# Feed-forward gate and up: one 512-wide product per high weight part, the two column halves added afterwards, high parts kept by ScalarE

## The chip, the cores and the metric

The kernel runs on one core of a Trainium2 chip (trn2). The time is device microseconds of that core. TensorE (PE in the profile, its weight loads PEld) multiplies into eight PSUM banks, VectorE (DVE) and ScalarE (ACT) read the banks, SyncE (SP) issues the weight loads. The engines meet only through semaphores.

## The reference

Two stacks of blocks over 256 tokens of width 1024. What the change touches is the feed-forward part of the second stack, which runs four times (two layers, one before and one after the mixer):

```
def swiglu(x, w_gate, w_up, w_down):
    return (jax.nn.silu(x @ w_gate) * (x @ w_up)) @ w_down
...
        h = swiglu(rms_norm_2(x, ng[0]), ffn_w_gate[l, 0], ffn_w_up[l, 0], ffn_w_down[l, 0])
        x = x + 0.5 * rms_norm_2(h, ng[1])
```

`w_gate` and `w_up` are 1024 by 2816, `w_down` is 2816 by 1024, all in float32.

## The kernel before

Every matrix product with weights is done with split operands. A weight w becomes a high part (w rounded to the reduced type that the profile calls fp32r) and a low part (w minus the high part); the activations are split in the same way. A product is then three: high by high, high by low, low by high.

In `ffn` the hidden width 2816 is cut into 22 chunks of 128. The weight tile of a chunk (1024 by 256: 128 columns of gate beside 128 of up) comes by two DMAs into a ring of four slots. Products are numbered m = 0 to 43, gate and up of chunk f being m = 2f and 2f+1. Each takes one bank (m modulo 8), 128 hidden features by 256 tokens, and 24 matmuls of 256 columns: for each of the 8 row blocks c the three of L3594 to L3596. A product waits until its bank is free and until its tile is split.

VectorE walks the chunks in a fixed order. For chunk f it scales the gate with the norm factors (L3617), multiplies the gate, which ScalarE has bent by Silu (L3607), with up (L3629), then splits a weight tile with `split_next` (a copy, L454, and a subtraction, L457, each 128 by 2048), then splits the hidden columns (copy L3634, subtraction L3637). There are two buffers for high parts, so the tile split in chunk f is that of chunk f+2, and it can start once TensorE has finished chunk f. ScalarE has one Silu per chunk and nothing else.

The norm factors are spread over the partitions by one small product (L783 in `scale_tensor`, after m = 1, into the unused second half of bank 0) and copied out by ScalarE (L754); the first L3617 waits for that. After `ffn`'s chunks, `land` multiplies the hidden columns with `w_down` (L902 to L904); its first weight tile is the last one that the chunk loop splits.

The order of the instructions on each engine is that of the code; no scheduler moves them.

Of the kernel before, what the change touches and what calls it, by code (L numbers as in the profile page):

```python
# [107 lines left out]
class Kit:  # L108


    def __init__(self, nc, ctx, ins, out):
# [25 lines left out]
        self.hT = (self.rounded("normed_columns", KC, T), self.rounded("normed", KC, T))  # L137
# [178 lines left out]
        self.sd_high = self.rw_own  # L316
        self.ft_low = self.rw_turned
# [119 lines left out]
    def split_next(self, dve, last):  # L437

        while self.splits in self.whole:
            self.splits += 1  # L440
        n = self.splits
        if n >= min(last, len(self.plan)):
            return
        self.splits += 1
        at = self.halved.index(n)
        w, high = self.tile(self.ring, n % RING, n), self.tile(self.high, at % HIGH, n)
        low = self.tile(self.ring_low, n % RING, n)

# [8 lines left out]
        dve.tensor_tensor(low, w, high.bitcast(F32), ALU.subtract).then_inc(self.split.sem, 1)  # L457

# [280 lines left out]
    def scale_scalar(self, act, wide=True):  # L739
# [11 lines left out]
        if wide:  # L751

            act.wait_ge(self.norm_spread.sem, self.norm_spread.start + 1)
            act.activation(self.wide[:, :], self.ps[:, 0, T:2 * T], ACT.Copy).then_inc(self.norm_wide.sem, 1)  # L754
# [19 lines left out]
    def scale_tensor(self, pe):  # L774
# [8 lines left out]
        pe.matmul(self.ps[:, 0, T:2 * T], self.c("ones"), self.wide[:, :], start=True, stop=True).then_inc(self.norm_spread.sem, 1)  # L783
# [2779 lines left out]
def ffn(k, l, i, nxt):  # L3563
# [4 lines left out]
    gated = k.take(4, T)  # L3568
    first = k.taken
# [3 lines left out]
    high, low = k.hT  # L3573
    with k.step(hold=True) as block:
# [5 lines left out]
        def _(pe):  # L3580
            for m in range(2 * FF_CHUNKS):
                f = m // 2 - BANKS // 2
                if f >= 0 and m % 2 == 0:

                    pe.wait_ge(k.vector_done.sem, k.vector_done.start + f + 1)
                elif f >= 0:

                    pe.wait_ge(k.evacuated.sem, k.evacuated.start + f + 1)
                w_high, w_low = k.weights(pe, first + m // 2)
                bank, w = k.ps[:, m % BANKS, 0:T], slice(m % 2 * P, (m % 2 + 1) * P)  # L3590
                for c in range(KC):
                    if m == 0:
                        k.column_ready(pe, c)
                    pe.matmul(bank, w_high[:, c, w], high[:, c, :], start=c == 0, stop=False)  # L3594
                    pe.matmul(bank, w_high[:, c, w], low[:, c, :], start=False, stop=False)  # L3595
                    mm = pe.matmul(bank, w_low[:, c, w], high[:, c, :], start=False, stop=c == KC - 1)  # L3596
                mm.then_inc(k.produced.sem, 1)
                if m == 1:
                    k.scale_tensor(pe)

        @block.scalar
        def _(act):
            k.scale_scalar(act)
            for f in range(FF_CHUNKS):

                act.wait_ge(k.vector_done.sem, k.vector_done.start + f + 1)
                act.activation(gated[:, f % 4, :], gated[:, f % 4, :], ACT.Silu).then_inc(k.scalar_done.sem, 1)  # L3607

        @block.vector
        def _(dve):  # L3610
            def scale_gate(f):

                dve.wait_ge(k.produced.sem, k.produced.start + 2 * f + 1)
                if f >= 4:

                    dve.wait_ge(k.evacuated.sem, k.evacuated.start + f - 3)
                dve.tensor_tensor(gated[:, f % 4, :], k.ps[:, 2 * f % BANKS, 0:T], k.wide[:, :], ALU.mult).then_inc(k.vector_done.sem, 1)  # L3617
# [5 lines left out]
            for f in range(FF_CHUNKS):  # L3623
                scale_gate(f)

                dve.wait_ge(k.produced.sem, k.produced.start + 2 * f + 2)

                dve.wait_ge(k.scalar_done.sem, k.scalar_done.start + f + 1)
                dve.tensor_tensor(hidden[:, f, :], gated[:, f % 4, :], k.ps[:, (2 * f + 1) % BANKS, 0:T],  # L3629
                                  ALU.mult).then_inc(k.evacuated.sem, 1)  # L3630
                k.split_next(dve, k.taken + 1)

                dve.wait_ge(k.evacuated.sem, k.evacuated.start + f + 1)
                dve.tensor_copy(hidden_parts[0][:, f, :], hidden[:, f, :]).then_inc(k.columns_split.sem, 1)  # L3634

                dve.wait_ge(k.columns_split.sem, k.columns_split.start + 2 * f + 1)
                dve.tensor_tensor(hidden_parts[1][:, f, :], hidden[:, f, :], hidden_parts[0][:, f, :].bitcast(F32),  # L3637
                                  ALU.subtract).then_inc(k.columns_split.sem, 1)
        k.scaled()
        k.produced.adds(2 * FF_CHUNKS)  # L3640
        k.vector_done.adds(FF_CHUNKS)
        k.scalar_done.adds(FF_CHUNKS)
        k.evacuated.adds(FF_CHUNKS)
        k.columns_split.adds(2 * FF_CHUNKS)
# [1683 lines left out]
```

## Time and profile before

| | |
|---|---|
| median of 3 runs | 3300.99 us (3296.38 to 3305.48) |
| profiled execution, span from first to last instruction | 3288.8 us |
| mean granted TensorE clock over the span | 0.940 |
| PE busy / PEld / DVE / ACT | 2849.4 / 2247.7 / 2441.3 / 770.4 us |
| L3594 to L3596, 1408 matmuls each | 396.0, 393.6 and 393.4 us busy |

The profile gives no time of the profiled execution but its span; the median of the runs is 12.2 us above it. Matmuls overlap in the pipeline, so the busy time of one (280 ns) is longer than the step from one start to the next; the steps are what counts. A granted clock of 1.00 is TensorE's upper level of 2.4 GHz, 0.50 its lower one of 1.2 GHz.

### The profile page before, as it was taken

Reading aid. Unit: us, or ns where it says so; the run is one execution under the profiler, and the core shown is the slowest. Engines: PE = TensorE matmul, PEld = TensorE weight load, DVE = VectorE, ACT = ScalarE, POOL = GpSimd, SP = SyncE. Lnnn points to the kernel's source line nnn. Section 1 sums busy time; section 2 is a strip of 40 time slices with the busy share of each in tenths; the row PEclk is TensorE's granted clock in tenths of the full one; section 3 lists DMA queues with packets and bytes.
Section 4 is the critical chain, followed back from the end, with each engine's and each line's share of the span. In section 5 each row is a group of like instructions: output and inputs, shape, how many; then the busy total and the mean of one; then the engine's idle time right before and its main releaser. Section 6 shows DMA issues by size and latency. Waiting matters only on the chain. (4 is left out here: it accounts for less than half of the span.)

```text
span 3288.8 us, 44512 instructions
## 1 busy us (share of the span) xinstructions
PE 2849.4 (87%) x17520; PEld 2247.7 (68%) x17520; DVE 2441.3 (74%) x4649; ACT 770.4 (23%) x1992; POOL 623.6 (19%) x520
## 2 busy tenths in 40 slices
PE   8999987777777889777777777999998999998898
PEld 8889853333333789533333326999887999997898
DVE  7455677777776886877777768878746878877786
ACT  4322222222222343222222222011323001023300
POOL 0000044444445100344444441000000000000000
PEclk9999998888988999998988988999989999999999
DMA  6454699999999637899999996665214666652464
GB/s 210 147 172 154 211 387 419 420 411 419 398 397 421 223 116 236 351 421 420 416 413 399 404 421 239 186 205 158 68 33 145 191 207 185 211 182 84 138 193 148
DMA packets 470273, 868.24 MB, mean 264 GB/s; under 512 B 18864, under 2 KB 398640, under 8 KB 402352
## 3 DMA queue, kind: packets, MB, share of 16 engines
q0 software_dynamic: 73728, 536.90, 39.6%
q1 hardware_dynamic: 396048, 328.24, 31.6%
q8 instruction: 139, 2.28, 0.3%
q14 instruction: 70, 0.57, 0.1%
q10 hardware_dynamic: 288, 0.24, 0.0%
HBM read 855.89 MB, written 9.44 MB: 263 GB/s over the span
## 5 line engine op out<-in xcount | busy, mean ns | idle before, releaser
L2802 PE MATMUL banks<-arena,arena 128*128 128x512 f32 x1744 | 906.6, 678 | 322.1 <-ACT arena L2879 321.9
L2802 PEld LDWEIGHTS banks<-arena,arena 128*128 128x128 f32 x1744 | 369.2, 219 | 841.0 <-issue 445.2
L2760 POOL DMA_INDIRECT arena<-in_peer_uv,arena x512 | 618.6, 1208 | 1304.2 <-PE banks L2802 633.4
L3037 DVE CUSTOM_DVE_ANT_0 arena<-arena,normed 128x1024 f32<-128x1024 f32 x512 | 625.7, 1222 | 228.8 <-DMA arena<-in_peer_uv,arena 226.4
L457 DVE TENSOR_TENSOR weight_ring_part<-weight_ring,weight_high_parts 128x2048 fp32r<-128x2048 f32 (+2 forms) x244 | 539.8, 2212 | 8.4
L3594 PE MATMUL banks<-normed_columns_part,weight_high_parts 128*128 128x256 f32 x1408 | 396.0, 281 | 2.8 <-DVE weight_ring_part L457 2.2
L3595 PE MATMUL banks<-normed_part,weight_high_parts 128*128 128x256 f32 x1408 | 393.6, 280 | 0.0
L3596 PE MATMUL banks<-normed_columns_part,weight_ring_part 128*128 128x256 f32 x1408 | 393.4, 279 | 0.0
L454 DVE CAST weight_high_parts<-weight_ring 128x2048 fp32r<-128x2048 f32 (+2 forms) x244 | 289.7, 1187 | 88.5 <-PE banks L904 63.4
L902 PE MATMUL banks<-weight_high_parts,arena_part 128*128 128x256 f32 x1200 | 336.8, 281 | 7.0 <-PEq L397 3.9
L903 PE MATMUL banks<-weight_ring_part,arena_part 128*128 128x256 f32 x1200 | 333.6, 278 | 0.0
L904 PE MATMUL banks<-weight_high_parts,arena_part 128*128 128x256 f32 x1200 | 333.5, 278 | 0.0
L3594 PEld LDWEIGHTS banks<-normed_columns_part,weight_high_parts 128*128 128x128 f32 x1408 | 268.3, 191 | 4.5 <-DVE weight_ring_part L457 3.2
L3595 PEld LDWEIGHTS banks<-normed_part,weight_high_parts 128*128 128x128 f32 x1408 | 266.6, 189 | 0.1
L3596 PEld LDWEIGHTS banks<-normed_columns_part,weight_ring_part 128*128 128x128 f32 x1408 | 266.3, 189 | 0.0
L1078 PE MATMUL banks<-normed_columns_part,weight_high_parts 128*128 128x256 f32 x816 | 237.9, 292 | 8.0 <-DVE weight_ring_part L457 4.4
L902 PEld LDWEIGHTS banks<-weight_high_parts,arena_part 128*128 128x128 f32 x1200 | 226.3, 189 | 8.7 <-issue 4.5
L1079 PE MATMUL banks<-normed_part,weight_high_parts 128*128 128x256 f32 x816 | 231.6, 284 | 0.0
L1080 PE MATMUL banks<-normed_columns_part,weight_ring_part 128*128 128x256 f32 x816 | 231.5, 284 | 0.0
L903 PEld LDWEIGHTS banks<-weight_ring_part,arena_part 128*128 128x128 f32 x1200 | 226.5, 189 | 0.2
L904 PEld LDWEIGHTS banks<-weight_high_parts,arena_part 128*128 128x128 f32 x1200 | 226.5, 189 | 0.0
L2879 ACT ACTIVATE arena<-constants,arena 128x128 f32<-128x128 f32 x436 | 141.7, 391 | 241.5 <-DVE arena L3048 239.3
(603 smaller groups left out, 4266.2 us busy)
## 6 DMA issues: line engine op xcount, KB each, us to landing
weight_ring<-in_ffn_w_gate SPq DMA_DIRECT2D x88, 512.0 KB, 3.7
weight_ring<-in_ffn_w_up SPq DMA_DIRECT2D x88, 512.0 KB, 4.8
weight_ring<-in_ev_w_in SPq DMA_DIRECT2D x33, 1024.0 KB, 5.5
weight_ring<-in_ffn_w_down SPq DMA_DIRECT2D x32, 1024.0 KB, 5.2
weight_ring<-in_od_w_in SPq DMA_DIRECT2D x23, 1024.0 KB, 5.3
weight_ring<-in_peer_wq SPq DMA_DIRECT2D x16, 1024.0 KB, 5.5
weight_ring<-in_xa_wkv SPq DMA_DIRECT2D x13, 1024.0 KB, 5.5
weight_ring<-in_ev_w_out SPq DMA_DIRECT2D x12, 1024.0 KB, 5.5
```

The lines of the kernel that those rows point to most:

```text
L454: dve.tensor_copy(high, w).then_inc(self.split.sem, 1)
L457: dve.tensor_tensor(low, w, high.bitcast(F32), ALU.subtract).then_inc(self.split.sem, 1)
L902: pe.matmul(bank(j, b), high[:, k, x], w_high[:, c, :], start=k == 0, stop=False)
L903: pe.matmul(bank(j, b), high[:, k, x], w_low[:, c, :], start=False, stop=False)
L904: mm = pe.matmul(bank(j, b), low[:, k, x], w_high[:, c, :], start=False, stop=k == kc - 1)
L1078: pe.matmul(bank, w_high[:, c, w], high[:, c, :], start=c == 0, stop=False)
L2760: pool.indirect_dma_start(out=ring[:, slot(i, s), :], out_offset=None, in_=table, in_offset=bass.IndirectOffsetOnAxis(ap=index[:, i % 2, s ...
L2802: mm = pe.matmul(k.ps[:, 2 * b + half, :], diag[:, g % 2, s, :], v, start=n == b * PEER_TOPK, stop=n == last_mixed[b])
L3037: dve.tensor_tensor_reduce(out=ring[:, here, 0:D], in0=ring[:, here, 0:D], in1=k.xn[:, i % NB, :], scale=1.0, scalar=0.0, op0=ALU.mult, op ...
L3594: pe.matmul(bank, w_high[:, c, w], high[:, c, :], start=c == 0, stop=False)
L3595: pe.matmul(bank, w_high[:, c, w], low[:, c, :], start=False, stop=False)
L3596: mm = pe.matmul(bank, w_low[:, c, w], high[:, c, :], start=False, stop=c == KC - 1)
```

## The change

High and low parts of the activations now lie one behind the other in memory (`both`), so that one matmul of 512 columns multiplies a high weight part with both. Its result fills a whole bank: the product with the low parts in the first half, with the high parts in the second. The third product (low weight by high activations, 256 columns) is added into the second half. So 24 matmuls of 256 columns become 8 of 512 and 8 of 256, and 24 weight loads become 16. The two halves are added behind: ScalarE copies the first half into memory (`copied`, four slots), VectorE adds the second half to it. ScalarE also takes over the copies that make the high parts: of the weight tiles, in two halves (`high_halves`), and of the hidden columns; VectorE keeps the subtractions (`low_halves`). The small product of the norm factors moves to bank 7.

```
+        self.both = self.rounded("normed", 2, KC, T)
+        self.hT = (self.both[:, 1], self.both[:, 0])
...
+    def high_halves(self, act, n):
+        at = self.halved.index(n)
+        act.wait_ge(self.loaded[n % RING].sem, self.loads(n))
+        signal, count = self.tile_freed[self.halved[at - HIGH]]
+        act.wait_ge(signal.sem, count)
+        for half in range(2):
+            w, high, _ = self.tile_half(n, half)
+            act.activation(high, w, ACT.Copy).then_inc(self.high_kept.sem, 1)
+    def low_halves(self, dve, n):
+        for half in range(2):
+            w, high, low = self.tile_half(n, half)
+            dve.wait_ge(self.high_kept.sem, self.high_kept.next())
+            dve.tensor_tensor(low, w, high.bitcast(F32), ALU.subtract).then_inc(self.split.sem, 1)
...
TensorE
-                    pe.matmul(bank, w_high[:, c, w], high[:, c, :], start=c == 0, stop=False)
-                    pe.matmul(bank, w_high[:, c, w], low[:, c, :], start=False, stop=False)
-                    mm = pe.matmul(bank, w_low[:, c, w], high[:, c, :], start=False, stop=c == KC - 1)
+                    if c < KC - 1:
+                        pe.matmul(bank, w_high[:, c, w], k.both[:, :, c, :], start=c == 0, stop=False)
+                    mm = pe.matmul(bank[:, 1, :], w_low[:, c, w], high[:, c, :], start=False, stop=False)
+                    if c == KC - 1:
+                        mm = pe.matmul(bank, w_high[:, c, w], k.both[:, :, c, :], start=False, stop=True)
...
ScalarE, for each chunk f
+                copy_half(2 * f)
                 act.wait_ge(k.vector_done.sem, k.vector_done.start + f + 1)
                 act.activation(gated[:, f % 4, :], gated[:, f % 4, :], ACT.Silu).then_inc(k.scalar_done.sem, 1)
+                copy_half(2 * f + 1)
+                if split_behind(f) is not None:
+                    k.high_halves(act, split_behind(f))
+                act.wait_ge(k.evacuated.sem, k.evacuated.start + f + 1)
+                act.activation(hidden_parts[0][:, f, :], hidden[:, f, :], ACT.Copy).then_inc(k.hidden_high.sem, 1)
...
VectorE, for each chunk f
+                add_halves(2 * f, gated[:, f % 4, :])
+                dve.tensor_tensor(gated[:, f % 4, :], gated[:, f % 4, :], k.wide[:, :], ALU.mult).then_inc(k.vector_done.sem, 1)
+                add_halves(2 * f + 1, hidden[:, f, :])
                 dve.wait_ge(k.scalar_done.sem, k.scalar_done.start + f + 1)
+                dve.tensor_tensor(hidden[:, f, :], hidden[:, f, :], gated[:, f % 4, :], ALU.mult).then_inc(k.evacuated.sem, 1)
+                if split_behind(f) is not None:
+                    k.low_halves(dve, split_behind(f))
+                dve.wait_ge(k.hidden_high.sem, k.hidden_high.start + f + 1)
                 dve.tensor_tensor(hidden_parts[1][:, f, :], hidden[:, f, :], hidden_parts[0][:, f, :].bitcast(F32),
```

VectorE in one chunk of the first feed-forward stage before. `arena_15490` is the gate, `arena_15486` the hidden columns, the signal `banks_evacuated` is raised by L3629:

```order
L3617 TENSOR_TENSOR arena_15490<-banks,norm_scale_columns 128x256 [waits products_ready]
L3629 TENSOR_TENSOR arena_15486<-arena_15490,banks 128x256 [waits scalar_done,products_ready]
L454 CAST weight_high_parts<-weight_ring 128x2048 [waits products_ready,weights_loaded3]
L457 TENSOR_TENSOR weight_ring_part_49<-weight_ring,weight_high_parts 128x2048 [waits weight_parts_split]
L3634 CAST arena_15487_part_15488<-arena_15486 128x256 [waits banks_evacuated]
L3637 TENSOR_TENSOR arena_15486_part_15489<-arena_15486,arena_15487_part_15488 128x256 [waits column_parts_split]
```

The same chunk now. `arena_15490` is `copied`, `arena_15489` the gate, `arena_15485` the hidden columns; the signals `head_projections_kept`, `cell_diagonals_ready`, `head_projections_ready` and `cell_keys_spread` are those that the code calls `half_copied`, `half_added`, `high_kept` and `hidden_high`:

```order
L3674 TENSOR_TENSOR arena_15489<-banks,arena_15490 128x256 [waits head_projections_kept]
L3687 TENSOR_TENSOR arena_15489<-arena_15489,norm_scale_columns 128x256 [waits cell_diagonals_ready]
L3674 TENSOR_TENSOR arena_15485<-banks,arena_15490 128x256 [waits head_projections_kept]
L3691 TENSOR_TENSOR arena_15485<-arena_15485,arena_15489 128x256 [waits scalar_done,cell_diagonals_ready]
L491 TENSOR_TENSOR weight_ring_part_49<-weight_ring,weight_high_parts 128x1024 [waits head_projections_ready] x2
L3696 TENSOR_TENSOR arena_15485_part_15488<-arena_15485,arena_15486_part_15487 128x256 [waits cell_keys_spread]
```

The two copies are gone from VectorE and two additions have come; no instruction of VectorE waits for TensorE any more, and all but L3687 (and the second wait of L3691) wait for ScalarE.

ScalarE from the norm factors to the end of the chunk loop before:

```order
L754 ACTIVATE norm_scale_columns<-banks 128x256 [waits norm_scales_spread]
L3607 ACT_TABLE_LOAD
L3607 ACTIVATE arena_15490<-arena_15490 128x256 [waits vector_done] x22
L926 UNCONDITIONAL_BRANCH
L928 ACT_TABLE_LOAD
```

ScalarE now, from the same place to the end of the first chunk:

```order
L788 ACTIVATE norm_scale_columns<-banks 128x256 [waits norm_scales_spread]
L3656 ACTIVATE arena_15490<-banks 128x256 [waits products_ready]
L3661 ACT_TABLE_LOAD
L3661 ACTIVATE arena_15489<-arena_15489 128x256 [waits vector_done]
L3656 ACTIVATE arena_15490<-banks 128x256 [waits products_ready]
L481 ACTIVATE weight_high_parts<-weight_ring 128x1024 [waits products_ready,weights_loaded2]
L481 ACTIVATE weight_high_parts<-weight_ring 128x1024
L3667 ACTIVATE arena_15486_part_15487<-arena_15485 128x256 [waits banks_evacuated]
```

One instruction per chunk has become six, in which copies and Silu take turns, and there is still one table load for the 22 chunks. The two copies of a weight tile (L481) stand behind the second `copy_half` (L3656), and that one behind the Silu (L3661), which waits for VectorE.

## Rows read from the trace of the kernel before

**Rows 1.** Windows (length; PE, PEld, DVE, ACT, POOL busy; PEclk; DMA): four chunk loops, a start.
```profile
2029.33:2142.55 113.22, 113.22 (x961) 113.22 (x962) 97.20 (x123) 8.92 (x22) 0.00 (x0) 1.00 0.62 184
2545.97:2655.30 109.33, 109.27 (x961) 109.07 (x961) 96.48 (x122) 8.38 (x20) 0.00 (x0) 1.00 0.64 191
2738.47:2847.59 109.12, 109.12 (x961) 109.07 (x961) 96.57 (x122) 8.37 (x20) 0.00 (x0) 1.00 0.64 191
3108.64:3218.96 110.32, 110.32 (x961) 110.32 (x962) 97.31 (x123) 8.83 (x22) 0.00 (x0) 1.00 0.63 189
sum 441.99, PE 441.92 PEld 441.68 DVE 387.56 ACT 34.51 POOL 0.00; mean PE 110.48 PEld 110.42 DVE 96.89 ACT 8.63 POOL 0.00
...
2016.00:2019.00 3.00, 3.00 (x16) 3.00 (x16) 2.97 (x4) 1.76 (x4) 0.00 (x0) 0.50 0.00 0
```

**Rows 2.** Timeline of PE at the start of the first stage.
```profile
2014.91 0.42 PE L3595 MATMUL banks<-normed_part,weight_high_parts 128*128 128x256 f32 x1
...
2015.98 0.42 PE L3594 MATMUL banks<-normed_columns_part,weight_high_parts 128*128 128x256 f32 x1
```

**Rows 3.** Timeline of PE, narrow products of split weights, 24 columns.
```profile
53.15 0.26 PE L1139 MATMUL banks<-weight_high_parts,normed_part 128*128 128x24 f32 x1
...
53.48 0.26 PE L1139 MATMUL banks<-weight_high_parts,normed_part 128*128 128x24 f32 x1
```

**Rows 4.** Timeline of PE, plain float32 products in series.
```profile
239.53 3.83 PE L601 MATMUL banks<-gain_row,weight_ring 128*128 128x256 f32 x17
```

**Rows 5.** Groups by line and shape: busy us, mean ns, idle before.
```profile
L601 PE MATMUL banks<-gain_row,weight_ring 128*128 128x256 f32 x256 | 57.2, 380 | 0.0
```

**Rows 6.** Timeline of DVE, first stage, chunk 0 to chunk 1.
```profile
2023.60 0.42 DVE L3617 TENSOR_TENSOR arena<-banks,norm_scale_columns 128x256 f32<-128x256 f32 x1 [2.34 <-ACT norm_scale_columns L754]
2025.40 0.42 DVE L3629 TENSOR_TENSOR arena<-arena,banks 128x256 f32<-128x256 f32 x1 [1.38 <-ACT arena L3607]
...
2026.99 2.29 DVE L457 TENSOR_TENSOR weight_ring_part<-weight_ring,weight_high_parts 128x2048 fp32r<-128x2048 f32 x1
2029.20 0.28 DVE L3634 CAST arena_part<-arena 128x256 fp32r<-128x256 f32 x1
2029.52 0.42 DVE L3637 TENSOR_TENSOR arena_part<-arena,arena_part 128x256 fp32r<-128x256 f32 x1
2029.86 0.42 DVE L3617 TENSOR_TENSOR arena<-banks,norm_scale_columns 128x256 f32<-128x256 f32 x1
2030.83 0.42 DVE L3629 TENSOR_TENSOR arena<-arena,banks 128x256 f32<-128x256 f32 x1 [0.55 <-ACT arena L3607]
```

**Rows 7.** Timeline of ACT, first stage, chunk 0 and chunk 1.
```profile
2023.18 0.38 ACT L754 ACTIVATE norm_scale_columns<-banks 128x256 f32<-128x256 f32 x1 [2.64 <-PE banks L783]
2023.58 1.28 ACT L3607 ACT_TABLE_LOAD   x1
...
2030.31 0.42 ACT L3607 ACTIVATE arena<-arena 128x256 f32<-128x256 f32 x1 [5.01 <-DVE arena L3617]
```

**Rows 8.** Waits of DVE in the third chunk loop: waited for, us, times, longest.
```profile
DVE arena L3629 <- ACT arena L3607: 11.1, 20, 0.6
```

**Rows 9.** Timeline of ACT elsewhere: Silu and copies in series, 1024 columns.
```profile
214.97 2.56 ACT L2227 ACTIVATE arena<-arena 128x256 f32<-128x256 f32 x8
217.44 0.90 ACT L2188 ACTIVATE arena<-banks 128x256 f32<-128x256 f32 x3
...
25.06 1.06 ACT L652 ACTIVATE gain_row<-arena 128x1024 f32<-128x1024 f32 x1 [2.02 <-DMA arena<-in_mem]
...
2015.53 1.11 ACT L746 ACTIVATE gain_row<-residual 128x1024 f32<-128x1024 f32 x1
```

**Rows 10.** Timeline of DVE behind the first chunk loop, second tile of land.
```profile
2143.83 1.22 DVE L454 CAST weight_high_parts<-weight_ring 128x2048 fp32r<-128x2048 f32 x1
2145.09 2.29 DVE L457 TENSOR_TENSOR weight_ring_part<-weight_ring,weight_high_parts 128x2048 fp32r<-128x2048 f32 x1
```

More of the change, by code:

```diff
@@ L737, in square_tile, with scale_scalar @@
                        accum_out=self.x_parts[:, b * 4 + j:b * 4 + j + 1]).then_inc(self.squared.sem, 1)
-    def scale_scalar(self, act, wide=True):
+    def scale_scalar(self, act, wide=True, bank=0):
         if self.unsquared:
@@ L782, in scale_tensor @@
         pe.wait_ge(self.norm_diag.sem, self.norm_diag.start + NB)
-        pe.matmul(self.ps[:, 0, T:2 * T], self.c("ones"), self.wide[:, :], start=True, stop=True).then_inc(self.norm_spread.sem, 1)
+        pe.matmul(self.ps[:, bank, T:2 * T], self.c("ones"), self.wide[:, :], start=True, stop=True).then_inc(self.norm_spread.sem, 1)
     def scaled(self, wide=True):
@@ L3568, in ffn @@
     gated = k.take(4, T)
+    copied = k.take(4, T)
     first = k.taken
@@ L3573, in ffn, with split_behind, halves @@
     high, low = k.hT
+    def split_behind(f):
+        n = first + 2 + f
+        return n if n <= k.taken else None
+    def halves(m):
+        first_half = k.ps[:, m % BANKS, 0:T]
+        return first_half, k.ps[:, m % BANKS, T:2 * T]
     with k.step(hold=True) as block:
@@ L3581, in _ @@
             for m in range(2 * FF_CHUNKS):
[L3582 to L3588, printed above, removed]
+                if m >= BANKS:
+                    pe.wait_ge(k.half_added.sem, k.half_added.start + m - BANKS + 1)
+                if m == BANKS - 1:
+                    pe.wait_ge(k.norm_wide.sem, k.norm_wide.start + 1)
                 w_high, w_low = k.weights(pe, first + m // 2)
-                bank, w = k.ps[:, m % BANKS, 0:T], slice(m % 2 * P, (m % 2 + 1) * P)
+                bank, w = k.ps[:, m % BANKS, :].rearrange("p (a t) -> p a t", a=2), slice(m % 2 * P, (m % 2 + 1) * P)
                 for c in range(KC):
@@ L3597, in _, with copy_half @@
+                    if c == KC - 1:
+                        mm = pe.matmul(bank, w_high[:, c, w], k.both[:, :, c, :], start=False, stop=True)
                 mm.then_inc(k.produced.sem, 1)
                 if m == 1:
-                    k.scale_tensor(pe)
+                    k.scale_tensor(pe, BANKS - 1)
         @block.scalar
         def _(act):
-            k.scale_scalar(act)
+            k.scale_scalar(act, bank=BANKS - 1)
+            def copy_half(m):
+                act.wait_ge(k.produced.sem, k.produced.start + m + 1)
+                if m >= 4:
+                    act.wait_ge(k.half_added.sem, k.half_added.start + m - 3)
+                act.activation(copied[:, m % 4, :], halves(m)[0], ACT.Copy).then_inc(k.half_copied.sem, 1)
@@ L3609, in _, with add_halves @@
         @block.vector
         def _(dve):
[L3611 to L3617, printed above, removed]
+            def add_halves(m, dst):
+                dve.wait_ge(k.half_copied.sem, k.half_copied.start + m + 1)
+                dve.tensor_tensor(dst, halves(m)[1], copied[:, m % 4, :], ALU.add).then_inc(k.half_added.sem, 1)
+                dve.wait_ge(k.half_added.sem, k.half_added.start + m + 1)
```

31 lines of the change are left out of this document (19 added, 12 removed).

## The prediction

> **What bounds the kernel now.** I looked first at the table of busy time, then at windows over the four feed-forward stages, then at the timelines of the engines there. In each chunk loop, from where chunk 2 starts to the first product of `land`, TensorE is busy for the whole stretch at a granted clock of 1.00 [rows 1]: 960 matmuls (20 chunks of 48) in 113.22, 109.33, 109.12 and 110.32 us, 5.66, 5.47, 5.46 and 5.52 us a chunk, 441.99 us in all. TensorE sets the end of these stretches. It has two paces at the same clock, 113.22/961 = 0.1178 us from matmul to matmul in the first stage and 109.12/961 = 0.1135 in the third; the fourth changes from one to the other. 256 cycles of 2.4 GHz are 0.1067.
>
> VectorE is close behind. From one multiplication of gate and up to the next it takes 2030.83 - 2025.40 = 5.43 us when TensorE does not hold it up [rows 6], and in the third loop it waits each time for the Silu, 20 times 0.55 us, and not for TensorE [rows 8]. So a gain on TensorE alone would end after a few hundredths of a microsecond per chunk in three of four stages; the rounds of VectorE and ScalarE have to shrink as well.
>
> **What TensorE gains.** Columns stay the same: 24 x 256 = 8 x 512 + 8 x 256. What can go is the part of a step that is not columns, 0.007 to 0.011 us. With 24 columns the step is (53.48 - 53.15)/3 = 0.11 us [rows 3], although 24 cycles are 0.01: this is the weight load. Load and 256 columns take almost the same time, so they hand over to each other with nothing to spare; at the lower clock (0.50, rows 1) the step is (2015.98 - 2014.91)/5 = 0.214 us [rows 2], 256 cycles of 1.2 GHz and nothing more, so the first microseconds of a stage gain nothing. Under a longer stream a load is hidden: 17 matmuls of 256 columns in plain float32 take 3.83 us, and one by itself lasts 0.38: (3.83 - 0.38)/16 = 0.2156 us a step [rows 4, 5], which is 512 cycles (0.2133) and only 0.002 more. The trace has no 512-wide product of split parts. From below it costs 0.2133, from above twice today's step, 0.2270 to 0.2356. I take 0.2156, the stream of the same number of cycles. The 256-wide ones that remain I leave at 0.1135 to 0.1178 (from below 0.1067). A chunk has 16 of each: 16 x (0.2156 + 0.1135) = 5.27 us, or 5.33 in the slower pace; ends 5.12 and 5.65.
>
> The Trainium skill, page "TensorE: Matmul & The Clock Gate", section "Back-to-back issue gap", gives a step of N/2.4 + 2.5 ns for matmuls at full clock: 109.2 ns at 256 columns, 215.8 at 512. At 256 the trace disagrees (113.5 to 117.8); at the length of 512 cycles it agrees (215.6). By the page a chunk would be an estimated 16 x 0.325 = 5.20 us.
>
> **What VectorE and ScalarE take per chunk.** The chain that returns to itself, each term from a row. Addition of the first half 0.42, gap to a dependent VectorE instruction 0.04 (2029.20 + 0.28 to 2029.52), scaling 0.42 [rows 6], hand-over to ScalarE 0.03 (2029.86 + 0.42 to 2030.31) [rows 6, 7]. Silu, whose follower starts 0.31 later (eight in 2.56: (2.56 - 0.42)/7), the copy of the second bank half, follower after 0.26 (three in 0.90), the first half of the weight copy 1.06 [rows 9]; the hand-over to VectorE 0.04 (2023.18 + 0.38 to 2023.60, rows 6 and 7). The subtraction of 2048 columns starts its follower after 2029.20 - 2026.99 = 2.21, that of 256 after 0.34 (2029.52 to 2029.86): 1.04 ns a column and 0.07 for each instruction, so two of 1024 make 2.29. Then 0.34 for the hidden columns, and the next addition follows. Sum 0.42 + 0.04 + 0.42 + 0.03 + 0.31 + 0.26 + 1.06 + 0.04 + 2.29 + 0.34 = 5.21 us. The other steps have room: the second weight copy and the hidden copy run while VectorE subtracts, and the copy of the next gate half too. Bounds: the copy is 1.11 beside a busy VectorE (2015.53, rows 9) and a hand-over can be 0.10 (2030.31 + 0.42 to 2030.83), which gives 5.32; from below 4.76, if ScalarE copied 1024 columns as fast as VectorE does (half of 1.22, rows 10). I take 5.21, from rows of the same length and engine.
>
> So TensorE's 5.27 to 5.33 and the round's 5.21 to 5.32 lie together, and whichever is longer counts. I take 5.30. 80 chunks: 441.99 - 424.0 = 18.0 us less.
>
> A rule that speaks against the edit: the Trainium skill, page "ScalarE: Activation LUTs", section "Rules for kernel authors", sends additions and the like to VectorE, which is faster per element. The trace agrees on the speed (VectorE copies 2048 columns in 1.22 us, ScalarE 1024 in 1.06), but with both copies kept on VectorE its chunk would be 0.46 + 0.34 + 0.46 + 0.34 + 2.29 + 0.34 = 4.23 plus 1.26 and 0.32, an estimated 5.8 us, above today's 5.5.
>
> **Start and end of a stage.** The stretch starts when tile 2 is split. Before: 2026.99 + 2.29 - 2023.18 = 6.10 us after ScalarE begins to copy the norm factors [rows 6, 7]. Now, from there: half copy from 0.26 to 0.64, table load to 1.94 (addition and scaling lie beside it), Silu, half copy and weight copy start at 1.96, 2.27, 2.53; subtractions from 3.63 to 6.00: the same. TensorE reaches this point about 0.3 us earlier and waits longer, since the norm factors come no sooner. Cost 0. At the end, VectorE gets to `land`'s second tile later: half copy, addition, multiplication, hidden copy and subtraction in series, 0.04 + 0.38 + 0.04 + 0.42 + 0.04 + 0.42 + 0.03 + 0.42 + 0.04 + 0.34 = 2.17 us after the last product, then 1.26 + 2.29 [rows 10], 5.7 us; `land` needs it after 48 steps, 5.45 to 5.65. That costs 0 to 0.3 us a stage; I take 1.2 us for four. Nothing is queued behind the other new waits that TensorE needs: it is seven banks ahead of the additions. The DMAs stay the same and are issued when a tile is freed, three chunks (16 us) ahead.
>
> Sum: 3288.8 - 18.0 + 1.2 = 3272.0 us of span. The runs' median lies 12.2 us above this span, which I keep: 3284 us.
>
> **Rivals.**
> 1. *The round is longer than TensorE, but under today's chunk* (5.35 to 5.45 us): a copy with rounding or the double wait of some instructions costs 0.1 more. For it: the round has three engine changes and no slack. 442 - 80 x 5.40 = 10, less 1.2: 3292 (3288 to 3297). Chance 0.17.
> 2. *512 columns cost two steps*, because a step's surplus goes with columns and not with loads, or because the moving operand lies in two pieces 8 KB apart. TensorE stays at 5.46 to 5.66: 3302. Against: the step of 0.2156 [rows 4, 5]. Chance 0.10.
> 3. *Slower: ScalarE's instructions don't overlap when each waits on a semaphore.* Place: Silu, half copy and weight copy, which stand in the round. Then the follower of Silu starts after 0.46 and that of the half copy after 0.42 (0.31 more together), and three hand-overs of 0.10 add 0.19: 5.21 + 0.50 = 5.71. It decides from 5.52 on, the mean of today. 80 x 0.19 = 15, plus 1.2: 3317. For it: every one of these has a wait. Against: ScalarE's rows in series have waits on TensorE too. Chance 0.08. (Table loads in turn with copies, 1.28 each, would cost far more, but the order has one load per stage.)
> 4. *TensorE drops below the round*: beside 512-wide products the 256-wide ones lose their surplus too, since the next load starts early enough, and a chunk is 5.2 us or less. Then the round decides at 5.21, 442 - 417 - 1 = 24: 3277. For it: the lower end above. Against: a weight load needs 0.11 by itself [rows 3], and half of the loads still lie under 256 columns. Chance 0.10. The step of the Trainium skill's page above would lead to this case.
>
> **How the numbers follow.** The forecast (5.26 to 5.34 us a chunk, 3281 to 3288) has 0.55. About 0.3%, 10 us, is what a measurement of this kernel can tell from no change. Faster than 3291: the forecast, rival 4 and a third of rival 1, 0.70. Within: the rest of rival 1 and rival 2, 0.22. Slower: rival 3, 0.08. The range 3274 to 3301 leaves out rival 3, about half of rival 2 and the far end of 5.12 us (442 - 410 - 1 = 31, 3270); the forecast's own range is 3281 to 3288.
>
> **What would show it.** In the profile after: 512-wide steps of 0.216 and pairs of 0.329 us at clock 1.00; the stretch of 20 chunks 105 to 107 us in each stage; VectorE in a round of 5.2 to 5.3 us, held by L491's wait for L481. TensorE's idle time before each chunk tells which of the two decides: none, if TensorE does. It would be wrong if the round were above 5.4, or if pairs took 0.34 and more.

## The result, and the profile after

| | before | after |
|---|---|---|
| median of 20 runs each | 3300.71 us | 3306.81 us |
| ratio, 95% interval | | 1.0025 (1.0013 to 1.0036) |
| profiled span | 3288.8 us | 3313.4 us |
| four chunk loops (windows) | 441.99 us | 451.59 us |
| first two chunks of the stages, from the first product | 56.4 us | 55.0 us |
| down projections behind the loops (`land`) | 228.1 us | 229.7 us |

The change made the kernel 0.25% slower; 3284 us was forecast. The ratio leaves out a run of 5597 us of the kernel before; the two medians by themselves give 1.0018.

The two profiled executions are 24.6 us apart, but 9.4 of this was there already when the first changed product started (2023.97 against 2014.56 us). The changed stages account for 9.6 - 1.4 + 1.6 = 9.8 us, of the size of the 8 (4 to 12) of the ratio; the other 5.4 lie outside the stretches of the table.

The windows of the four chunk loops after the change answer to [rows 1] (length; busy time of PE, PEld, DVE, ACT, POOL; granted clock; DMA share; GB/s):

```profile
2037.93:2150.83 112.90, 112.90 (x640) 98.29 (x641) 87.16 (x143) 67.66 (x121) 0.00 (x0) 1.00 0.62 185
2558.69:2671.58 112.89, 112.89 (x640) 98.33 (x641) 87.15 (x143) 67.58 (x121) 0.00 (x0) 1.00 0.62 184
2754.88:2867.79 112.91, 112.91 (x641) 98.34 (x642) 87.16 (x143) 67.58 (x121) 0.00 (x0) 1.00 0.62 185
3130.06:3242.95 112.89, 112.89 (x641) 98.30 (x642) 87.15 (x143) 67.67 (x121) 0.00 (x0) 1.00 0.62 185
sum 451.59, PE 451.58 PEld 393.25 DVE 348.61 ACT 270.50 POOL 0.00; mean PE 112.90 PEld 98.31 DVE 87.15 ACT 67.62 POOL 0.00
```

TensorE is still busy all the time at clock 1.00, now with 640 matmuls in place of 960, and PEld is free for 14.6 us of each loop: weight loads did get hidden. Yet all four loops take 112.9 us, 5.64 a chunk: as long as the first loop of before (113.22), and longer than its others (109 to 110). Behind TensorE, DVE fell from 97 to 87 us and ACT rose to 68; neither decides. The timeline of PE inside the first loop shows the steps:

```profile
2100.08 0.39 PE L3638 MATMUL banks<-normed_part,weight_high_parts 128*128 128x512 f32 x1
2100.31 0.28 PE L3639 MATMUL banks<-normed_part,weight_ring_part 128*128 128x256 f32 x1
2100.43 0.39 PE L3638 MATMUL banks<-normed_part,weight_high_parts 128*128 128x512 f32 x1
2100.66 0.28 PE L3639 MATMUL banks<-normed_part,weight_ring_part 128*128 128x256 f32 x1
2100.78 0.40 PE L3638 MATMUL banks<-normed_part,weight_high_parts 128*128 128x512 f32 x1
```

From L3638 to L3638 are 0.35 us (0.3525 over a long stretch); the 512-wide product takes 0.234 of it, not 0.2156, and the 256-wide one 0.119. 16 x 0.3525 = 5.64. The round of VectorE and ScalarE, first the timeline of DVE, then that of ACT, early in the first loop [answering rows 6 and 7]:

```profile
2040.71 2.36 DVE L491 TENSOR_TENSOR weight_ring_part<-weight_ring,weight_high_parts 128x1024 fp32r<-128x1024 f32 x2
2042.99 0.42 DVE L3696 TENSOR_TENSOR arena_part<-arena,arena_part 128x256 fp32r<-128x256 f32 x1
2043.32 0.42 DVE L3674 TENSOR_TENSOR arena<-banks,arena 128x256 f32<-128x256 f32 x1
2043.78 0.43 DVE L3687 TENSOR_TENSOR arena<-arena,norm_scale_columns 128x256 f32<-128x256 f32 x1
2044.96 0.42 DVE L3674 TENSOR_TENSOR arena<-banks,arena 128x256 f32<-128x256 f32 x1 [0.76 <-ACT arena L3656]
2045.41 0.42 DVE L3691 TENSOR_TENSOR arena<-arena,arena 128x256 f32<-128x256 f32 x1
2045.90 1.23 DVE L491 TENSOR_TENSOR weight_ring_part<-weight_ring,weight_high_parts 128x1024 fp32r<-128x1024 f32 x1
```

```profile
2039.04 0.42 ACT L3661 ACTIVATE arena<-arena 128x256 f32<-128x256 f32 x1 [2.03 <-DVE arena L3687]
2039.36 0.36 ACT L3656 ACTIVATE arena<-banks 128x256 f32<-128x256 f32 x1
2039.63 2.00 ACT L481 ACTIVATE weight_high_parts<-weight_ring 128x1024 fp32r<-128x1024 f32 x2
2041.52 0.41 ACT L3667 ACTIVATE arena_part<-arena 128x256 fp32r<-128x256 f32 x1
```

From one L491 to the next: 2045.90 - 2040.71 = 5.19 us (5.21 forecast). Silu's follower starts 0.32 later, the half copy's 0.27.

### The profile page after: what moved, and what is told of

It is laid out like the page before. It is cut to its first block and busy times, and to the rows that moved or that the text cites. A ratio compares the mean times of both kernels' runs of the same rounds, so it can differ in the third digit from the quotient of the medians.

```text
span 3313.4 us, 42468 instructions
## 1 busy us (share of the span) xinstructions
PE 2876.1 (87%) x16112; PEld 2202.4 (66%) x16112; DVE 2400.3 (72%) x4737; ACT 1021.2 (31%) x2424; POOL 630.3 (19%) x520
## 5 line engine op out<-in xcount | busy, mean ns | idle before, releaser
L3071 DVE CUSTOM_DVE_ANT_0 arena<-arena,normed 128x1024 f32<-128x1024 f32 x512 | 625.8, 1223 | 230.6 <-DMA arena<-in_peer_uv,arena 228.1
L3638 PE MATMUL banks<-normed_part,weight_high_parts 128*128 128x512 f32 x1232 | 447.1, 400 | 2.5 <-DVE weight_ring_part L491 1.8
L3639 PE MATMUL banks<-normed_part,weight_ring_part 128*128 128x256 f32 x1408 | 368.4, 282 | 0.0
L463 DVE TENSOR_TENSOR weight_ring_part<-weight_ring,weight_high_parts 128x2048 fp32r<-128x2048 f32 (+3 forms) x160 | 347.3, 2171 | 5.5
L3639 PEld LDWEIGHTS banks<-normed_part,weight_ring_part 128*128 128x128 f32 x1408 | 265.9, 189 | 15.7
L3638 PEld LDWEIGHTS banks<-normed_part,weight_high_parts 128*128 128x128 f32 x1232 | 233.1, 189 | 53.4 <-DVE weight_ring_part L491 3.1
L460 DVE CAST weight_high_parts<-weight_ring 128x2048 fp32r<-128x2048 f32 (+3 forms) x160 | 187.2, 1170 | 90.6 <-PE banks L938 64.6
L1112 PE MATMUL banks<-normed_part,weight_high_parts 128*128 128x256 f32 x816 | 237.4, 291 | 7.8 <-DVE weight_ring_part L463 4.2
L1113 PE MATMUL banks<-normed_part,weight_high_parts 128*128 128x256 f32 x816 | 230.8, 283 | 0.0
L1114 PE MATMUL banks<-normed_part,weight_ring_part 128*128 128x256 f32 x816 | 230.7, 283 | 0.0
L2902 ACT ACTIVATE arena<-arena,norm_statistics 128x4 f32<-128x4 f32 (+1 forms) x132 | 39.1, 297 | 605.2 <-DVE arena L3071 605.2
L491 DVE TENSOR_TENSOR weight_ring_part<-weight_ring,weight_high_parts 128x1024 fp32r<-128x1024 f32 x168 | 198.3, 1222 | 5.6
```

The lines of the kernel that those rows point to most:

```text
L3071: dve.tensor_tensor_reduce(out=ring[:, here, 0:D], in0=ring[:, here, 0:D], in1=k.xn[:, i % NB, :], scale=1.0, scalar=0.0, op0=ALU.mult, op ...
L3638: pe.matmul(bank, w_high[:, c, w], k.both[:, :, c, :], start=c == 0, stop=False)
L3639: mm = pe.matmul(bank[:, 1, :], w_low[:, c, w], high[:, c, :], start=False, stop=False)
```

## The experiments

Where pace is spoken of, it is the mean time from start to start of TensorE's matmuls, all at granted clock 1.00. "Split columns" are columns of split parts, and an odd step is a matmul of another width put between 256-wide ones. "Fast" is 0.1133 us for 256 split columns, "slow" 0.1177.

**Steps by themselves.** TensorE alone runs streams of steps of 256, pairs of 512 and 256, and 512, each quiet, beside VectorE, beside ScalarE, beside both and beside a DMA; then other widths and data.

```
for r in range(12):   # "wide"; wide_one takes 512 columns in one piece, wide_zero zeros
    c = r % KC
    mm = pe.matmul(pairs, w_high[:, c, w], k.both[:, :, c, :], start=r == 0, stop=r == 11)
```

> No model is computed: after the first loads only streams of products of split weights run, in stretches of 7 groups of 6144 columns; first the 256-wide order of before, then the 512/256 order of the change, then 512-wide ones alone, each once with nothing beside it, with VectorE subtracting 2048 columns, with ScalarE copying 1024, with both, and with 512 KB loads; then 512-wide in one piece of memory, 384-wide, and activations of zero. Theory A (the surplus goes with columns, not with loads): alone, too, a 512-wide step is about 0.234 us and a 256-wide one 0.113 to 0.118, whatever runs beside it. Theory B (the two pieces of memory): 512-wide 0.234 in two pieces, 0.216 in one. Theory C (ScalarE's or VectorE's traffic slows TensorE's reading): 0.216 alone, 0.234 beside ScalarE or VectorE. Theory D (the numbers): zeros run at 0.216 and 0.109, the others slower.

Timeline of PE in that kernel, like matmuls in a row gathered into one line: the first four are 512-wide, quiet, beside ScalarE, beside both, beside the DMA; then one piece of memory, 384 columns, zeros:

```profile
221.68 6.69 PE L5350 MATMUL banks<-normed_part,weight_high_parts 128*128 128x512 f32 x28
...
261.81 6.46 PE L5350 MATMUL banks<-normed_part,weight_high_parts 128*128 128x512 f32 x27
...
283.74 6.46 PE L5350 MATMUL banks<-normed_part,weight_high_parts 128*128 128x512 f32 x27
...
303.81 6.46 PE L5350 MATMUL banks<-normed_part,weight_high_parts 128*128 128x512 f32 x27
...
315.71 4.59 PE L5358 MATMUL banks<-normed_part,weight_high_parts 128*128 128x512 f32 x19
...
337.78 6.52 PE L5362 MATMUL banks<-normed_part,weight_high_parts 128*128 128x384 f32 x36
...
377.68 6.69 PE L5354 MATMUL banks<-arena_part,weight_high_parts 128*128 128x512 f32 x28
```

A line's time is the steps and one whole matmul (0.39; 0.34 for 384). (6.69 - 0.39)/27 = 0.2333 quiet, (6.46 - 0.39)/26 = 0.2335 beside the others (beside VectorE alone it was 0.2333 too), 0.2333 from one piece and with zeros, (6.52 - 0.34)/35 = 0.177 at 384. So the two pieces, the other engines, the DMA and the data are out as causes. Of the streams of 256-column steps the first five and the last ran at 0.1133; the one behind the 384-wide steps, which was the one with zeros, ran at 0.1178.

**ScalarE's copies alone.** The products as before; ScalarE keeps the high parts of weights and hidden columns.

```
-  k.split_next(dve, k.taken + 1)
+  k.high_halves(act, split_behind(f))   # ScalarE
+  k.low_halves(dve, split_behind(f))    # VectorE
```

> TensorE as before (24 products of 256 columns), only the high parts are kept by ScalarE. Theory A: TensorE decides; the four chunk loops take 110 to 113 us for 20 chunks as before, the total is that of before within 0.2%. Theory C (ScalarE's traffic): the step is 0.118 in all four loops, 113 us each, and the total about 0.25% above before, as with the whole change.

It took 3294.57 us, ratio 0.9986 (0.9972 to 1.0000). Three of its loops took 108.9 us and one 113.2 (windows further below): ScalarE's copies beside TensorE do not make every loop slow, and theory C falls.

**The change with its wide product cut in two:**

```
-  pe.matmul(bank, w_high[:, c, w], k.both[:, :, c, :], ...)            # 512 columns
+  pe.matmul(bank[:, 0, :], w_high[:, c, w], low[:, c, :], ...)         # 256
+  pe.matmul(bank[:, 1, :], w_high[:, c, w], high[:, c, :], ...)        # 256
```

> The change with each 512-wide product cut into two 256-wide ones into the same two bank halves (24 loads again), all else as in the change. Theory A without a share for the loads: 48 steps of 0.113 to 0.118, a chunk 5.44 to 5.66 us, total between before and the change (ratio 0.999 to 1.003). If the loads did have a share it is slower than the change by 16 x 0.011 x 80 = 14 us (ratio 1.007).

It took 3290.1 us, ratio 0.9977 (0.9963 to 0.9991): faster than both kernels, and below the 0.999 to 1.003 that was expected. Its windows of the four loops:

```profile
2035.89:2144.82 108.93, 108.93 (x960) 108.93 (x961) 87.12 (x143) 67.10 (x121) 0.00 (x0) 1.00 0.65 191
2549.54:2662.72 113.18, 113.18 (x961) 113.18 (x962) 87.14 (x143) 67.61 (x121) 0.00 (x0) 1.00 0.62 184
2746.30:2859.47 113.17, 113.17 (x961) 113.17 (x961) 87.13 (x143) 67.62 (x121) 0.00 (x0) 1.00 0.62 184
3118.60:3227.52 108.92, 108.92 (x960) 108.92 (x961) 87.13 (x143) 67.15 (x121) 0.00 (x0) 1.00 0.64 192
```

Here a loop of 256-wide steps takes 108.9 or 113.2 us, wholly one or the other. (In the fourth loop of the kernel before the pace changed midway, behind a single step that a short wait had drawn out to 0.188 us.) The wide product's 112.9 is no better than the slow pace, and no loop or stream of it showed a faster one. Undoing the wide product alone takes the loss away; the copies and additions cost nothing that shows.

**The wide product alone**, with the high parts kept on VectorE:

```
-  k.high_halves(act, split_behind(f))
-  act.activation(hidden_parts[0][:, f, :], hidden[:, f, :], ACT.Copy)
...
-  k.low_halves(dve, split_behind(f))
+  k.split_next(dve, k.taken + 1)
+  dve.tensor_copy(hidden_parts[0][:, f, :], hidden[:, f, :])
```

> The 512-wide products and the added halves, but the high parts copied by VectorE as before. By the sum of the rows VectorE's chunk is 5.8 us: it then decides instead of TensorE's 5.64, 80 x 0.16 = 13 us more than the change, ratio to before about 1.006. If VectorE's chunk hides beside TensorE, as the change: 1.0025.

It took 3393.26 us, ratio 1.0286 (1.0264 to 1.0309): far above what was expected. Window of the first loop, and waits of PE and DVE in it (waited for, us, times, longest):

```profile
2037.70:2168.88 131.18, 117.54 (x640) 98.00 (x640) 113.31 (x161) 21.50 (x60) 0.00 (x0) 1.00 0.53 158
...
PE banks L3638 <- DVE weight_ring_part L463: 14.5, 20, 1.5
DVE arena L3669 <- ACT arena L3656: 15.1, 20, 0.8
```

A chunk takes 6.56 us, and TensorE waits for VectorE's subtraction in each of the 20. VectorE's chunk was an estimated 5.8; the missing 0.76 is its wait for the half copy of up (15.1/20), which ScalarE makes only behind Silu. The change has this wait too (2044.96 above), but its VectorE is rid of two copies in each chunk. So the halves added behind need ScalarE's copies: without them this kernel is 95 us slower than before (3297.94 in the same series).

**What sets the pace.** TensorE alone again; between streams of 72 steps stands one odd step or a pause.

```
mm = pe.matmul(bank[:, 0:n], w_high[:, 0, w], flat[:, 0:n], start=True, stop=True)   # n = 512, 384, 128, 24
```

> No model is computed: TensorE alone runs stretches of matmuls on two weight tiles. First part: 24 times three groups of 24 split-part matmuls of 256 columns, and ahead of each, in turn: nothing, one matmul of 512, 384, 128 or 24 columns, or a pause in which ScalarE copies 256, 1024 or 4 x 1024 columns; each of the eight three times. Second part: six groups of 12 matmuls each of other shapes. Open: what sets the pace of 256-column steps (0.1133 or 0.1177 us at granted clock 1.00). Theory P1, phase: where a stream starts against something that runs by itself; then one kind of interruption is followed by both paces. Theory P2, history: a longer step (384 or 512) leaves 0.1177 behind, a pause or a shorter step brings 0.1133 back, the same in all three repeats. Theory P3: one pace in all 24 stretches (0.1133). Where a column's surplus lies: if in reading the moving operand's four bytes, bfloat16 takes 0.213 to 0.216 us at 512 columns and 0.107 to 0.110 at 256, and plain float32 0.2133 to 0.216 at 256; if in TensorE or in writing the banks, bfloat16 takes 0.233 at 512. Weight load: if the fast pace of 256 columns is the load's, loading 64 weight columns for 128 changes the 256-column step (below 0.113, or up to 0.1167, the 0.456 ns a column of the 512-wide step), and not the 512-column one; if not, both stay. 128 and 64 split columns: 0.11 each, the load.

Timeline of PE around a 384-wide step (L5330), the second of three:

```profile
119.13 0.28 PE L5325 MATMUL banks<-normed_part,weight_high_parts 128*128 128x256 f32 x1
119.25 0.28 PE L5326 MATMUL banks<-normed_part,weight_high_parts 128*128 128x256 f32 x1
119.37 0.28 PE L5327 MATMUL banks<-normed_part,weight_ring_part 128*128 128x256 f32 x1
119.49 0.34 PE L5330 MATMUL banks<-normed_part,weight_high_parts 128*128 128x384 f32 x1
119.66 0.28 PE L5325 MATMUL banks<-normed_part,weight_high_parts 128*128 128x256 f32 x1
...
120.00 0.28 PE L5325 MATMUL banks<-normed_part,weight_high_parts 128*128 128x256 f32 x1
...
120.34 0.28 PE L5325 MATMUL banks<-normed_part,weight_high_parts 128*128 128x256 f32 x1
```

Three steps take 0.36 us ahead of it (119.13 to 119.49) and 0.34 behind (119.66 to 120.00 to 120.34). A pace lasts until something interrupts it. Behind 384 columns it was fast three times of three, twice from slow; behind 128 and 24 slow, six of six; behind 512 it turned over each time, once to fast and twice to slow; behind a pause of 0.8 us it was slow and of 1.4 us fast, each three of three; behind a pause of 4.2 us fast twice and slow once; behind nothing unchanged. Theory "history" falls (a longer step does not leave the slow pace behind each time), and chance does not fit the repeats; a phase, which the length of the odd step shifts, would fit, but was not shown: in the first experiment the stream behind a long series of 384-wide steps was slow, though it was also the one of zeros.

Timeline of PE, other shapes in the same kernel (the bfloat16 and the plain float32 operands are zeros; zeros changed nothing for split parts of 512 columns above):

```profile
281.84 3.40 PE L5342 MATMUL banks<-normed_part,weight_high_parts 128*128 128x128 f32 x29
...
307.71 6.64 PE L5342 MATMUL banks<-arena_part 128*128 128x512 bf16 x30
...
339.72 6.64 PE L5342 MATMUL banks<-arena 128*128 128x256 f32 x30
...
377.79 3.38 PE L5342 MATMUL banks<-normed_part,weight_high_parts 128*64 128x256 f32 x27
```

With one matmul of 0.28, 0.38, 0.38 and 0.28 taken off: split parts of 128 columns (3.40 - 0.28)/28 = 0.111, as much as 24 columns took [rows 3], so the weight load by the prediction's reading; bfloat16 of 512 columns (6.64 - 0.38)/29 = 0.216; plain float32 of 256 the same 0.216; 256 split columns with only 64 weight columns to load 0.119, longer, not shorter. The extra 0.017 us of a 512-wide step belongs to split parts, neither to the columns' number nor to the banks, which bfloat16 writes alike. So the fast pace is not simply the load's: with half the weight columns it did not appear.

**An odd step in the kernel.** On the kernel with ScalarE's copies alone, a 384-wide product, overwritten right after, ahead of three of the 40 column parts of a loop:

```
+  if m in (6, 18, 30):
+      pe.matmul(k.ps[:, m % BANKS, 0:384], w_high[:, 0, w],
+                k.both.rearrange("p a c t -> p (a c t)")[:, 0:384], start=True, stop=True)
```

> Kernel of e2_scalar_alone (TensorE's three 256-column products as before, high parts kept by ScalarE) with one product of 384 columns more ahead of the products of three column parts (numbers 6, 18 and 30 of the 40) in each of the four feed-forward stages; what it computes is overwritten. It costs 3 x 0.177 us a stage. In e5_paces a stream of 256-column steps ran at 0.1133 us a step behind each of three such products, twice where it had run at 0.1178 before. Theory phase: the pace is a lasting state of the stream which an odd step can set; behind the 384-column step it is the fast one, in the kernel as in the bare stream. Then from step 6 on all four stages run at 0.1133 to 0.1140, a stage takes 122.0 to 123.0 us (first to last product) in each profile, and the median lies 2 to 6 us below that of e2 (3294.6), ratio to before 0.997. Rival, chance: an odd step throws the dice again, and three of three was luck; then one to two of four stages still run at 0.1175 for a third or more of their length, and the median is that of e2 or 1 to 2 us above it. Rival, data or place: the pace belongs to a place of the program, then the same stages are slow as in e2 (the third).

> Kernel of e3_two_of_256 (the change with its 512-wide product as two of 256 columns, halves added behind) with the same 384-column product ahead of parts 6, 18 and 30 in each feed-forward stage. One look, for four more stages: theory phase expects 0.1133 to 0.1140 us a step from part 6 on in all four, 122.5 to 123.5 us a stage, where e3 had two stages of 126.6 at 0.1177. Rival chance: one to three of twelve stretches between the odd steps, or more, at 0.1177. Span 3285 to 3295 by the first, 3290 to 3300 by the second.

The second expectation is that of the same odd steps in the change with its wide product cut in two. Behind each of the 24 odd steps of the two kernels the pace was fast, four times where it had been slow; behind the other 20 it had been fast already. The loops took 109.4 to 109.7 us in all eight stages. The second kernel took 3291.1 us in its one run. But the first had a median of 3296.58, ratio 0.9997 (0.9984 to 1.0011): no gain, where 2 to 6 us below the kernel without odd steps had been expected. Its windows, first loop and the down projection behind it:

```profile
2032.68:2142.12 109.44, 109.44 (x965) 109.44 (x964) 69.67 (x102) 54.94 (x81) 0.00 (x0) 1.00 0.64 191
...
2142.12:2199.95 57.83, 57.83 (x494) 57.83 (x492) 38.28 (x30) 4.76 (x15) 0.00 (x0) 1.00 0.64 214
```

57.83 for 491 steps is the slow pace, 0.1178, and so it was behind all four loops. In the kernel without odd steps the projection was slow behind each of three fast loops, and fast behind the one slow loop, the third:

```profile
2039.94:2148.86 108.92, 108.92 (x961) 108.92 (x961) 69.64 (x102) 54.93 (x81) 0.00 (x0) 1.00 0.64 191
...
2744.30:2857.47 113.17, 113.17 (x960) 113.17 (x961) 69.65 (x102) 54.99 (x81) 0.00 (x0) 1.00 0.61 184
...
2148.86:2206.70 57.84, 57.84 (x494) 57.84 (x493) 38.27 (x30) 4.76 (x15) 0.00 (x0) 1.00 0.65 214
...
2857.47:2913.28 55.81, 55.81 (x494) 55.77 (x493) 38.25 (x30) 4.75 (x15) 0.00 (x0) 1.00 0.67 222
```

Without a pause between them, the step from loop to projection turned the pace over, here as in the kernel before, where two loops that ended at the slow pace handed the fast one on to the projection, and two loops at the fast pace handed on a slow start that a wait in the projection ended. What odd steps gave in the loops was given back there: loops and projections together took 673.5 us in both kernels. So two more, at the second tile of the projection:

```
+  if behind_gate and j == 0 and t == 1:
+      pe.matmul(self.ps[:, NB + b, 0:384], high[:, t * KC, x],
+                w_high.rearrange("p c n -> p (c n)")[:, 0:384], start=True, stop=True)
```

> Kernel of e6_odd_step with two more products of 384 columns, ahead of the two column parts of the second of the twelve weight tiles of the down projection (`land`) in each feed-forward stage, where the weights are the moving operand. In e6 all four chunk loops ran at 0.1133 to 0.1140 us a step, but the 490 steps of the down projection behind each ran at 0.1178, four of four; in e2 three were slow, in the kernel before none (0.1133 or mixed). Theory: e6's gain in the loops was given back there: a fast loop runs without a gap into a slow down projection. Then here the stretch behind the odd steps (some 430 steps) runs at 0.1133 in all four stages, 1.9 us less each, 7.7 in all less 4 x 2 x 0.17 = 1.4 for the steps: the median lies 5 to 7 us below that of e6 (3296.6), 0.9975 to 0.9985 of before. Rival: with the roles of the operands changed 384 columns don't set the pace, and the down projections stay at 0.1178: the median is that of e6 plus 1.

It took 3286.84 us, ratio 0.9959 (0.9945 to 0.9972), the best version and 10 us below the one with odd steps in the loops alone, where 5 to 7 had been expected: products that compute nothing gain over a version without them. First loop and projection, now both fast in all four stages:

```profile
2028.86:2138.29 109.43, 109.43 (x964) 109.43 (x964) 69.63 (x102) 54.95 (x81) 0.00 (x0) 1.00 0.64 191
...
2138.29:2194.53 56.24, 56.24 (x496) 56.24 (x495) 38.27 (x30) 4.75 (x15) 0.00 (x0) 1.00 0.66 220
```

Loops and projections: 667.0 us.

**More of them**, 40 in all, also in the other long streams:

> Kernel of e8_odd_step_down with such products in the other long streams too: ahead of column parts 3, 9 and 17 of every multi-part projection with the weights stationary, and ahead of two parts (the fourth and the ninth) of those with the weights moving, some 40 to 60 products of 0.17 us in the whole kernel. Theory: the pace is a state which an odd step sets; outside the feed-forward stages e6 had about 1700 steps in slow streams of over 48 steps, of which 138 to 378 lie in one piece. Steps of the pace are worth 4.4 ns each: at most 7.5 us, less 6 to 10 us for the odd steps themselves where the stream was fast already. So the median is that of e8 within 4 us, either way. Rival: waits between the parts throw the dice again and the steps are a pure cost: e8 plus 6 to 10 us.

It took 3294.17 us, ratio 0.9986 (0.9971 to 1.0001): 7 us above the version with 20, as the rival had it. The trace gives 4.5 us of this to the 20 further steps themselves. Most of them stood in streams that were fast already; only three stood in a plainly slow one, and behind one the slow pace came. The rest of the 7 us is less than what the two intervals leave open.

**The five odd steps on the kernel before**, nothing of the change:

> The kernel before, with nothing of the change, and the five odd products (384 columns) of e8_odd_step_down in each feed-forward stage: three in the chunk loop, two in the down projection. It tells what of e8's gain (3286.8, 0.9959 of before) is the pace alone and what the high parts kept by ScalarE add. Theory 1, the pace alone: loops of 122.4 to 123.5 us in all four stages (the profile of before had 127.8, 123.1, 122.6, 124.4), down projections at 0.1133; the median within 3 us of e8's. Theory 2, VectorE decides beside a fast TensorE: its round takes 5.43 us a chunk in the profile of before and TensorE needs 48 x 0.1133 = 5.44, so that TensorE waits now and then, each wait throws the pace again, and loops of 123 to 125 us and a median 4 to 8 us above e8's follow.

It took 3291.25 us, ratio 0.9981 (0.9970 to 0.9992), loops of 109.4 to 109.8 from their third chunk on. The median lies 4 us above that of the best version: in the range of the second theory, beyond the 3 of the first. But the waits that the second names came in one loop of four (109.78), and the 4 us lie elsewhere. So the odd steps alone give some 8 us, and ScalarE's copies beside them another 4, by the medians of two series whose intervals just meet. The profiles show where these 4 are: loops and projections take 667.2 and 667.0 us, but the first two chunks of the four stages 56.2 and 52.4. Windows of these chunks added up, for the kernel before with odd steps, then for the best version:

```profile
sum 56.24, PE 52.37 PEld 50.72 DVE 41.39 ACT 21.95 POOL 0.00; mean PE 13.09 PEld 12.68 DVE 10.35 ACT 5.49 POOL 0.00
...
sum 52.41, PE 50.80 PEld 49.62 DVE 37.12 ACT 30.59 POOL 0.00; mean PE 12.70 PEld 12.41 DVE 9.28 ACT 7.65 POOL 0.00
```

## Why the prediction was wrong

- **The step that failed** is the price of the 512-wide product: "I take 0.2156, the stream of the same number of cycles." It measured 0.2333 in streams of its own and 0.234 in the loops, and the pair 0.3525, where 0.34 and more was to show that the prediction is wrong. The bound from above held it (0.2270 to 0.2356); the choice was wrong. I took the row that had the cycle count, plain float32, which the runs show to be another kind of stream; doubling the row of split parts, the same operands, would have given a chunk of 16 x (0.2270 + 0.1135) = 5.45 to 16 x (0.2356 + 0.1178) = 5.65 us, that is today's, and no gain; 5.64 was measured. Behind it stood a premise of that part, that a step's surplus is "the part of a step that is not columns": at 512 columns, with the load hidden, a surplus of 0.020 over 512 cycles remained.
- **Rival 2** was the case, by the first of its two reasons; two pieces of memory cost nothing. Over the cycles of its columns a step of split parts takes 0.011 us more at 256 (slow pace), 0.017 at 384 and 0.020 at 512. Its price, 3302, was too low, since it left the loops as long as they were. The wide product showed no fast pace in any loop or stream, and before ran three of its four profiled loops in it for the most part [rows 1]: 451.6 against 442.0.
- **The second pace** was seen [rows 1] and then carried along as a width of the term. It was as large as the whole gain that the change was after (48 x 0.0044 = 0.21 us a chunk against 18.0/80 = 0.22), and the wide product's own pace had to be compared with both.
- **The round** was right in its sum (5.19 for 5.21) and its links (0.32 and 0.27 for 0.31 and 0.26); the two subtractions took 2042.99 - 2040.71 = 2.28 for 2.29. Rival 3, ScalarE's instructions in series, fell with them; rivals 1 and 4 had nothing to decide, as the round stayed below TensorE.
- **The last term of the sum**, 12.2 us from the profiled span to the median, is no constant: after the change the median lies 6.6 us below the profiled span. In every run whose span is on record the run's own time is about 2 us above it; the rest of the 12.2 says that the profiled execution of before was faster than most of its runs.
- **Start and end**: the first chunks gained 1.4 us in four stages where I had put 0; the ends cost 1.6 for my 1.2, by a wait of TensorE for the second tile of `land`, as named.
- **The rule of the Trainium skill** (page "TensorE: Matmul & The Clock Gate", section "Back-to-back issue gap", N/2.4 + 2.5 ns) gives 215.8 ns at 512 columns; the section calls it the gap of a single matmul. bfloat16 took 216 ns a step in a stream here; split parts took 233.3. I noted that it failed at 256 columns of split parts, and took it as borne out at 512 by a row of plain float32.

What stays open: what the two paces are, why split parts need more than their columns' cycles, and why single executions differ as they do: the profiled one of before is some 10 us faster than its median, that of the halved version 10 us slower than its own. So the gain of that version is read from medians alone. The pace does not explain the difference in the one place where it can be tried: ahead of the first changed product both kernels run the same matmuls and are 9.4 us apart, of which steps under 0.125 us make 0.3, added up from the traces. Windows of that stretch, before and after:

```profile
0.00:2014.56 2014.56, 1643.71 (x7209) 1076.95 (x7209) 1475.86 (x3236) 524.91 (x1347) 623.60 (x520) 0.92 0.85 333
...
0.00:2023.97 2023.97, 1656.46 (x7208) 1082.78 (x7209) 1475.30 (x3236) 525.14 (x1347) 630.26 (x520) 0.91 0.85 331
```

The granted clock stood at its lower level, 0.50, for 323 us of it before and for 348 after. That would be a cause, but no run shows it to be the cause.

## What to carry to other kernels

Price a new shape of an instruction from a row of the same operand kind, scaled up, before one that only has the same cycle count; where the two disagree, the range must reach the first. Where one engine sets the end, look whether its steps have more than one pace at the same clock: a stage that falls into the fast one can hand a slow one to the next, so sum both stages before calling it a gain. Merging instructions pays only for the part of a step that the merged one really sheds. The median of a kernel is not its profiled span plus a constant: compare medians with medians, and stage with stage.

## What the runs showed of the hardware

- 256-column matmuls of split parts run at 0.1133 or 0.1177 us, both at granted clock 1.00, and keep a pace for hundreds of steps. VectorE, ScalarE and a DMA beside them left the fast pace as it was (first experiment); an odd step, a pause or a change of the operands' roles can turn it. One 384-wide step between 256-wide ones of a chunk loop was followed by the fast pace 48 times of 48; five of these 48 steps, and the first one in each of eight projections, stood in a slow stream.
- Split parts take 0.177 us at 384 columns and 0.2333 at 512, the latter also with zeros; bfloat16 0.216 at 512.
- Loading 64 weight columns in place of 128 made the 256-column step longer (0.119 us).
